# Memory keys of a decoder layer as three products of rounded halves

### What is the reference?

```python
def _rmsnorm(x, g):
    return x * lax.rsqrt(jnp.mean(x * x, axis=-1, keepdims=True) + EPS) * g
...
# D_MODEL = 1024, SEQ = 1024, N_MEM = 256, 4 heads of 256
    x = x + y_mix @ w_mix_out[l]                      # GLA and RG-LRU heads
    hq = _rmsnorm(x, g_xattn[l])
    hm = _rmsnorm(mem, g_mem[l])
    xq = (hq @ w_xq[l]).reshape(bsz, s, XATTN_HEADS, XATTN_HEAD_DIM)
    xk, xv = jnp.split(hm @ w_xkv[l], 2, axis=-1)     # xk: the memory keys
    sc = jnp.einsum('bshd,bmhd->bhsm', xq, xk) * (XATTN_HEAD_DIM ** -0.5)
    p = jax.nn.softmax(sc, axis=-1)
    att = jnp.einsum('bhsm,bmhd->bshd', p, xv).reshape(bsz, s, D_MODEL)
    x = x + att @ w_xo[l]
    ...                                               # gated ConvFFN, final norm
```

### What was edited?

The key slots become split slots: ScalarE rounds each (`round_key`), GpSimd makes the low half, and a key tile is 24 float32r matmuls in place of 8 float32 ones. ScalarE also rounds the memory, ahead of the GELU; GpSimd makes `m_lo` right after the halves of (`k`, 1), in the place of `gm`. Tiles 2 and 3 go to PSUM banks 4 and 5, with their waits; `pT` moves to another address.

```diff
-SPLIT_KINDS = ("xr", "gk", "k", "xt", "xv", "out")
+SPLIT_KINDS = ("xr", "gk", "k", "xk", "xt", "xv", "out")
...
 def hi_by(n):
-    return "act" if ORDER[n][0] == "out" else "pool"
+    return "act" if ORDER[n][0] in ("xk", "out") else "pool"
...
-        m_lo = at("m_lo", [P, KT, N_MEM], F32R, R1 + 2 * 33 * P)
+        m_lo = at("m_lo", [P, KT, N_MEM], F32R, R1 + 24 * KIB)
...
-        pT = at("pT", [P, XHEADS, 2, N], F32, R1 + 22 * KIB)
+        pT = at("pT", [P, XHEADS, 2, N], F32, R1 + 2 * OWN_T)
...
+        KEY_BANKS = (2, 3, 4, 5, 2, 3, 0, 1)
...
             def memory():
 
-                pool.wait_ge(s_mg, KT)
-                pool.wait_ge(s_kd, 2)
-                pool.wait_ge(s_ex, 3)
-                pool.wait_ge(s_ex_in, 4)
-                pool.tensor_scalar(m_hi[:, :, :], gm[:, :, :], 1.0, 1.0, ALU.mult, ALU.mult).then_inc(s_mhi, 1)
                 pool.wait_ge(s_mhi, 1)
                 pool.tensor_tensor(m_lo[:, :, :], gm[:, :, :], m_hi[:, :, :].bitcast(F32),
                                    ALU.subtract).then_inc(s_mh, 1)
...
-                if ORDER[n] == ("xt", PRE - 1):
+                if ORDER[n] == ("k", 1):
                     memory()
...
             def keys(i):
                 n = SLOT["xk", i]
                 ready(n)
-                pe.wait_ge(s_mg, KT)
-                if i == 0 or i == 2:
-
-                    pe.wait_ge(s_evac, len(BIG) - 1 if i == 0 else len(BIG))
+                pe.wait_ge(s_mh, 1)
+                if i == 0:
+
+                    pe.wait_ge(s_evac, len(BIG) - 1)
+                elif i == 2:
+
+                    pe.wait_ge(s_mstd, 2)
                 elif i >= 6:
 
                     pe.wait_ge(s_khd, 2)
                 elif i >= 4:
                     pe.wait_ge(s_xke, i - 3)
-                project(ps[:, (i + 2) % 4, 0:N_MEM], n, lambda k: gm[:, k, :]).then_inc(s_xk, 1)
+                for k in range(KT):
+                    ws = slice(k * P, (k + 1) * P)
+                    for p, (w, m) in enumerate(((w_hi, m_hi), (w_hi, m_lo), (w_lo, m_hi))):
+                        mm = pe.matmul(ps[:, KEY_BANKS[i], 0:N_MEM], w[:, SPLIT_AT[n] % SPLIT, ws], m[:, k, :],
+                                       start=(k == 0 and p == 0), stop=(k == KT - 1 and p == 2))
+                mm.then_inc(s_xk, 1)
...
                 for k in range(KT):
-                    if c == 0 and k % 6 == 0:
-
-                        pe.wait_ge(s_xke, 6 if k else 5)
+                    if c == 0 and k == 0:
+
+                        pe.wait_ge(s_evac, len(BIG))
+                    elif c == 0 and k >= 4 and k % 2 == 0:
+                        pe.wait_ge(s_xke, 3 + k // 2)
...
             pe.wait_ge(s_ve, GLA_HEADS)
+            pe.wait_ge(s_xke, 4)
             for c in range(PRE):
...
+            def round_key(i):
+
+                n = SLOT["xk", i]
+                act.wait_ge(*loaded(n))
+                act.wait_ge(*used(SPLIT_SLOTS[SPLIT_AT[n] - SPLIT]))
+                act.activation(w_hi[:, SPLIT_AT[n] % SPLIT, :], raw(n)[:, :], ACT.Identity).then_inc(s_hi["act"], 1)
...
                 act.activation(gm[:, k, :], mem_raw[:, k, :], ACT.Identity, scale=col("g_mem", k)).then_inc(s_mg, 1)
+            act.wait_ge(s_mg, KT)
+            act.activation(m_hi[:, :, :], gm[:, :, :], ACT.Identity).then_inc(s_mhi, 1)
...
             act.activation(m_rec[:, :], ps[:, 5, 0:2], ACT.Sqrt, scale=1.0 / D, bias=eps[:, 0:1]).then_inc(s_mstd, 1)
+            round_key(0)
+            round_key(1)
...
             act.activation(gk_a[:, :, :], gk_a[:, :, :], ACT.Ln, bias=1.0).then_inc(s_lse, 1)
+            round_key(2)
             load_table(ACT.Exp)
...
                 act.activation(bsum[:, j, 0:PRE * CH - 1], bsum[:, j, 0:PRE * CH - 1], ACT.Exp,
                                scale=scale).then_inc(s_ex, 1)
+                if j == 0:
+                    round_key(3)
...
+            round_key(4)
+            round_key(5)
             for h in range(2):
                 own_value(h)
...
             act.activation(og[:, :, :], og[:, :, :], ACT.Silu).then_inc(s_silu, 1)
+            round_key(6)
+            round_key(7)
...
                 dve.wait_ge(s_xk, i + 1)
-                dve.tensor_tensor(xk[:, i, :], ps[:, (i + 2) % 4, 0:N_MEM], m_rstd[:, :], ALU.mult).then_inc(s_xke, 1)
+                dve.tensor_tensor(xk[:, i, :], ps[:, KEY_BANKS[i], 0:N_MEM], m_rstd[:, :], ALU.mult).then_inc(s_xke, 1)
```

### What does the profiler show before the change?

How to read it: one execution, slowest core, us unless ns; L and a number is a source line. 1 busy time by engine, 2 the same in 40 slices (tenths; PEclk the granted TensorE clock), 3 DMA queues, 4 the chain that set the end, 5 groups by cost and what they waited for, 6 DMA issues and landing times.

```text
span 409.2 us, 6478 instructions; the slowest of 8 cores (382.7 to 409.3 us)
## 1 busy us (share of the span) xinstructions
PE 400.0 (98%) x2582; PEld 353.6 (86%) x2582; DVE 224.9 (55%) x408; ACT 169.7 (41%) x284; POOL 103.3 (25%) x80
## 2 busy tenths in 40 slices
PE   7999999999999999999999999999999999999994
PEld 6789866776888988999799899799999999999993
DVE  4693998987599090123149211221266655665664
ACT  4794378888680231202113020322255344334445
POOL 2798291003000555930019490000000000000000
PEclk9998999999999888888888888888999999999999
DMA  6994606000508515302699987705998999999501
GB/s 140 346 306 174 207 1 236 22 2 0 170 37 243 221 51 189 122 2 78 245 300 332 346 293 232 231 2 148 262 279 249 312 317 322 320 307 329 191 1 51
DMA packets 22653, 77.91 MB, mean 190 GB/s; under 512 B 2720, under 2 KB 3680, under 8 KB 22496
## 3 DMA queue, kind: packets, MB, share of 16 engines
q1 hardware_dynamic: 22336, 76.72, 58.1%
q10 hardware_dynamic: 288, 0.79, 0.6%
HBM read 76.97 MB, written 0.52 MB: 189 GB/s over the span
## 4 chain that ended last, share of the span: by engine, by line
PE 87%; ACT 3%; DVE 3%; DMA 3%; SPq 2%; issue 1%; DVEq 0%
PE ps L547 41%; PE ps L557 10%; PE ps L994 7%; PE ps L890 6%; PE ps L744 6%; PE ps L859 4%; DMA x<-xT 3%; DVE squares L1265 2%; PE ps L652 2%; PE ps L588 2%; PE ps L817 1%; PE ps L955 1%; PE ps L917 1%; PE ps L717 1%; SPq L396 1%
## 5 line engine op out<-in xcount | busy, mean ns | idle before, releaser
L448 POOL TENSOR_SCALAR w_hi<-raw_own 128x1024 fp32r<-128x1024 f32 x13 | 15.2, 1165 | 89.1 <-DMA raw_own<-xtok 44.3
L547 PE MATMUL ps<-ht,raw_h 128*128 128x130 f32 (+1 forms) x288 | 35.2, 282 | 0.0
L547 PEld LDWEIGHTS ps<-ht,raw_h 128*128 128x128 f32 x288 | 34.7, 198 | 0.3
L547 PEld LDWEIGHTS ps<-ht,raw_own 128*128 128x128 f32 x272 | 33.3, 198 | 0.7
L547 PE MATMUL ps<-ht,raw_own 128*128 128x130 f32 (+1 forms) x272 | 33.6, 282 | 0.0
L547 PE MATMUL ps<-gm,raw_own 128*128 128x256 f32 x128 | 32.9, 421 | 0.0
L547 PEld LDWEIGHTS ps<-ht,raw_gla 128*128 128x128 f32 x272 | 31.4, 191 | 0.5
L547 PE MATMUL ps<-ht,raw_gla 128*128 128x128 f32 (+1 forms) x272 | 31.5, 275 | 0.0
L547 PEld LDWEIGHTS ps<-gm,raw_own 128*128 128x128 f32 x128 | 27.0, 213 | 4.6 <-issue 0.2
L453 POOL TENSOR_TENSOR w_lo<-raw_own,w_hi 128x1024 fp32r<-128x1024 f32 x12 | 28.5, 2377 | 1.0
L1196 ACT ACTIVATE conv<-gate,par 128x128 f32<-128x128 f32 x22 | 10.9, 497 | 40.9 <-DVE gate L1589 40.8
(11 more groups left out here) (263 smaller groups left out, 891.2 us busy)
## 6 DMA issues: line engine op xcount, KB each, us to landing
raw_own<-wstream SPq DMA_DIRECT2D x54, 512.0 KB, 6.8
raw_gla<-wstream SPq DMA_DIRECT2D x39, 512.0 KB, 7.2
raw_h<-wstream SPq DMA_DIRECT2D x32, 512.0 KB, 6.7
x<-xT SPq DMA_DIRECT2D x7, 512.0 KB, 10.8
raw_own<-xtok SPq DMA_DIRECT2D x7, 512.0 KB, 6.6
mem_raw<-memT SPq DMA_DIRECT2D x1, 1024.0 KB, 6.3
x<-xown SPq DMA_DIRECT2D x1, 520.0 KB, 9.0
raw_own<-wstream SPq DMA_DIRECT2D x4, 128.0 KB, 7.2
```

The source lines that it names most:

```text
L448: pool.tensor_scalar(w_hi[:, i % SPLIT, :], raw(n)[:, :], 1.0, 1.0, ALU.mult, ALU.mult).then_inc(s_hi["pool"], 1)
L547: mm = pe.matmul(out, w[:, k * P:(k + 1) * P], rhs(k), start=(i == 0), stop=(i == KT - 1))
```

### What were the times without the change?

| | before |
|---|---|
| time, median of 3 runs | 412.13 us (411.06 to 412.63) |
| the profiled execution: its own time | 411.5 us |
| span of its slowest core | 409.3 us |
| span and granted clock, cores 0 to 5 | 407.3 to 409.3 us, 0.917 to 0.926 |
| span and granted clock, cores 6 and 7 | 382.7 and 385.3 us, 1.000 and 0.991 |
| PE busy | 400.0 us (98%) |
| DVE, ACT, POOL busy | 224.9, 169.7, 103.3 us |
| DMA | 77.91 MB, mean 190 GB/s |
| chain that ended last | PE 87%, ACT 3%, DVE 3%, DMA 3% |

### What was expected?

The prediction took TensorE to bound the kernel where the change acts. From 412.1 us it took 8 for key tiles and added 0.5 for delays, summing to 404.6; it forecast 404.5 us, 8 times in 10 between 401.5 and 408.0.

### What happened to the run time?

The edit cost 1.9% of the run time.

| | before | after |
|---|---|---|
| median of 10 runs each | 412.98 us | 421.24 us |
| ratio | | 1.0194 (95%: 1.0135 to 1.0253) |
| the profiled execution: its own time | 411.5 us | 421.8 us |
| span of its slowest core | 409.3 us | 420.0 us |
| spans of the cores with a clock of 0.97 or more | 382.7, 385.3 us | 391.6 to 396.2 us |

The kernel became slower by 8 us, where 8 us less had been forecast. The ratio leaves disturbed runs out. Cores at nearly full clock lost as much as the slowest ones (about 10 us), so the loss has to be looked for in the order of the work. The page of the kernel after, slowest core (core 0): busy times, the slices of TensorE and of its clock, and the chain that ended last.

A forecast was written before the change was run, and what follows sets the result against it.

The forecast's parts named there:

- What is added lies on idle engines: GpSimd, idle 35 us ahead of 135 us, and ScalarE, idle 15 us before the first own value, have room; 0.5 us charged in all.
- The gate's chain starts some 2 us later: Roundings 0 and 1 wait for weights and delay the gate; decayed keys, done at 123 us, read at 146, absorb some 2 us.
- The saving of a key tile: On TensorE, 24 rounded products replace a 4.38 us float32 tile: 1.2 us less per tile at 0.81, about 8 us in all.
- the rounding of the fifth and sixth key may hold TensorE for a microsecond: On ScalarE these roundings stand ahead of the own values; late weights may hold TensorE a microsecond, within the 0.5 us charged.
- The rival, a longer stretch of low clock: Dense passes keep TensorE's clock low 40 us more, giving 8 us back, ending at 412.5 us; no chance of its own given.

### Why was the prediction wrong?

- **The main cause of the outcome.** VectorE instructions with two operands in SBUF, however short, wait for the GpSimd instruction under way. The change gave GpSimd more work, which slowed VectorE's chain of the gate, and so VectorE came late to its 14 subtractions of 128x128 (the level differences) and met GpSimd where it works without a gap. They took 18.3 us in place of 2.9 on the slowest core; on four other cores it was the 14 multiplications behind them (the level products), 10.8 to 15.1 us in place of 5.9 to 9.0. TensorE stood idle for 6 to 12 us on every core. With GpSimd held back until these instructions were done, and nothing else altered, the changed kernel went from 1.0165 to 0.9957 of the time before. With 14 subtractions that nobody reads added on GpSimd to the kernel before, and nothing of the change, the time rose by 4.3%. With the low halves of the keys all but left out of the changed kernel it was still 1.2% slower than before, as the level products met GpSimd's work on the token slots; with that work held back too it was 1.0% faster than before. The traces show the blocking instruction by instruction: a difference that started at 139.36 us ended at 141.84, just behind the GpSimd instruction that ended at 141.68. The Trainium skill, "SBUF — State Buffer", section "Who interferes with whom", says that a VectorE instruction with two SBUF inputs contends with a GpSimd instruction that reads SBUF, and that one with at most one SBUF input does not, outside the 2-port modes. By these rows the trace agrees: evacuations with one operand in PSUM kept their 0.42 and 1.2 us beside a busy GpSimd, and a 2-column instruction with both in SBUF went from 0.14 to 2.23 us. Two kinds with a single SBUF operand were held as well, a copy of two columns (2.32 us in place of 0.17) and a `tensor_scalar` of 2048 columns (3.14 in place of 1.22); whether they ran in a 2-port mode no run here shows.
- **The step that failed: "What is added lies on idle engines."** The prediction charged 0.5 us for all the work added on GpSimd and ScalarE. It counted GpSimd's 35 idle microseconds and found that the new work fits into them. It did, by time; but VectorE was busy in them, and this idleness was what made VectorE fast. In place of the 0.5 us TensorE lost 11.2 us of idle time on a core at full clock. The kernel before held the warning: in its trace, three of the level products took 2.29, 1.12 and 2.43 us in place of 0.28 while the halves of the token slots were made, from 140 to 146 us. TensorE had other work then and did not show it. The prediction priced no rival of this kind.
- **"The gate's chain starts some 2 us later", which the slack absorbs.** Behind two of ScalarE's roundings the chain's first step on ScalarE started 0.03 to 1.15 us after its input was ready (0.03 us before), so the delay was smaller than forecast. The chain was slowed further on, by GpSimd: the decayed keys at its end were done at 132.2 us on core 0 in place of 123.4 on core 3 before, of which 2.3 us is that core 0 stood later in its work anyway. VectorE's product in the recurrence took 3.42 us in place of 1.22, the long scans 5.98 in place of 3.93, the short ones 2.88 in place of 0.71. The slack did absorb the delay of the decayed keys themselves; but the level differences stand behind them on VectorE, and the delay carried them into the stretch where GpSimd is busy without a gap.
- **The saving of a key tile was mis-sized.** The prediction took 1.2 us for each tile at a clock of 0.81 and about 8 us in all. The pace of 0.13 us for 256 columns at 0.81 held, 3.2 us for a tile; but the 4.38 us of the float32 tile included an end that the next work overlaps, which starts 4.20 us after it (146.32 - 142.12), so a tile gains 1.0 us there. At full clock the prediction scaled its terms to 3.5 and 2.6 us, 0.9 us a tile, which is 7.2 us for eight (it wrote 7.5). Measured are 0.120 us between matmuls and 2.88 us for a tile ((130.55 - 119.04) / 4 on a core at full clock), against 3.45 us for the float32 tile ((132.03 - 118.22) / 4). That is 0.57 us for each tile, 4.6 for eight. With the collision and the low halves away, the kernel gained 4.9 us, which is near it.
- **That the rounding of the fifth and sixth key may hold TensorE for a microsecond** was right: 1.0 to 1.7 us on three cores.
- **The rival, a longer stretch of low clock,** did not happen. Where a core was at 0.81 before, it was so for about 160 us (130 to 290 us on core 3); after the change two cores had it from about 236 to 396 us and two from about 25 to 170 us, which is no longer. On a chip where all cores had 0.97 or more the loss was 1.65% all the same.
- The balance for two cores at full clock, one of each kernel: 0.8 us later at the first key, 11.2 us idle, 1.3 us for transposes that ran slower after the hole, less 4.6 us of matmul time, is 8.7 us; their spans differ by 8.9 us (391.6 and 382.7).

### What carries over to other kernels?

GpSimd's idle time is free only where VectorE has no instructions that wait for it: here those with two SBUF operands, and also a copy and a `tensor_scalar` from SBUF to SBUF. Before moving work there, look at what VectorE does in the same microseconds, and count its instructions rather than their lengths: a short one can wait for a whole GpSimd instruction, so fourteen of 0.28 us took 18 us. If the work must go there, hold it by one wait until a run of short VectorE instructions is over, and then look at the next such run, as the collision can move to it.

### What did the runs show of the hardware?

- Where both engines are busy they come in turn, three VectorE instructions to two of GpSimd in these rows: one is held until a low half ends, the next until the rounding behind it ends, and a third gets through before the next low half. So the VectorE rows show 2.4, 1.1 and 0.28 us again and again, the first two about the length of a low half (2.45) and of a rounding (1.08).
- GpSimd is held as well: its 2.36 us subtraction took 3.39 us where it started (118.92 us) just after VectorE's `tensor_scalar` of 2048 columns (118.84 to 120.06 us) had begun, and the 14 added subtractions took 2.34 to 4.22 us each.
- Three-product matmuls of 256 columns follow each other every 0.120 us at a granted clock of 1.00 (2.4 GHz) and every 0.133 us at 0.81: the low clock costs them 11%, while the float32 tile goes from 3.45 to 4.20 us, 22%. A change from one to the other so gains more on a slow core (1.0 us a tile) than on a fast one (0.57 us).
- After 11 us without work, TensorE's 14 transposes took 3.22 us in place of 1.69, with a granted clock of 0.55 in that window.
